# Value columns of the next layer's input projection computed tile by tile in the combination of the layer before it

## The chip, the cores and the metric

One core of a Trainium2 chip runs the whole program. TensorE (PE, with its weight loads shown as PEld) multiplies, VectorE (DVE), ScalarE (ACT) and GpSimd (POOL) work on the results, and SyncE (SP) issues transfers. The metric is the device time of one execution in microseconds, and the time of the kernel before is the median of three.

## What is computed

The reference is one inference step of a two-layer backbone over 640 tokens of width 1024: 128 context tokens and 512 latent tokens, so five tiles of 128. Each layer does

```python
h = rms_norm(x, norm1_g) * (1.0 + sc1) + sh1
qa, ia, fza, fzb, ga, qg, kg, vg, qw, kw, vw = split_proj(h @ w_in)
...
x = x + g1 * (jnp.concatenate([o_a, o_g, o_w], axis=-1) @ w_out)
h = rms_norm(x, norm2_g) * (1.0 + sc2) + sh2
x = x + g2 * moe(h, router_w, router_b, w_gate_up, w_down)
```

The change concerns `ia`, 256 of the 2560 columns of `h @ w_in`. They are the values that the gated recurrence of the layer reads. All arithmetic is in float32.

## The kernel before, in words

The program is written by hand: each stage is a block, and in it each engine has its own list of instructions, ordered as written, with semaphores between the engines. A block ends when all five engines have met at a barrier. For each layer the blocks are the projection, the attention with the recurrence, the output projection with the router, and the experts with the combination. The scale and shift of the second layer's norm are ready before the experts start, so the combination of the first layer (lines 1925 to 1992 and 2029 to 2057) already prepares the input of the second projection.

**The combination.** For each token tile t, POOL gathers two rows of expert results per token, DVE adds them and the residual, ACT squares the row (line 1978), POOL takes the power that gives the reciprocal root (line 1870), and ACT scales the tile (line 1984, semaphore `s_xn`). PE then turns the tile with eight transposes into the four-bank ring of PSUM banks 0 to 3 (line 1934), and ACT and DVE read four of the eight pieces each into `hT`, applying scale and shift (lines 1990 and 2054, semaphores `s_eva` and `s_ev`). From the third tile on, a tile's transposes wait for the evacuation of the tile two before it.

**The projection.** PE turns two cached key tiles (lines 623 and 624). Then follow the gate groups: six groups (`NTI`) of eight steps over the chunks k of the width, each step a 128x512 matmul for the latent tokens and a 128x128 one for the context (lines 634 and 635). ACT takes the sigmoids of each group, and for the last two DVE multiplies (lines 744 and 745, semaphore `s_qm`). Then PE goes through `items`: five `ia` groups of eight 128x256 matmuls (line 661), ten `glob` and `win` groups for queries and keys (lines 667 and 670), five `rest` groups (line 664). Item n writes PSUM bank n % 4; the first four wait for `s_qm`, later ones for the evacuation of the item four before them (`s_ze`). ACT copies every item out; for `ia` it copies into `va` (line 700). Between the items PE turns the finished query and key tiles into banks 4 and 5 (line 645). The trace writes every float32 matmul as two records, so an `ia` group of eight matmuls has sixteen.

**Loads.** The weights `W` are cut in five column blocks. `B_GATES` and `B_QI` (which holds the `ia` columns in its second half) of the next layer are loaded before the experts begin, while `B_GLOB`, `B_WIN` and `B_REST` share memory with the expert weights and are issued by SP at the start of the projection (line 607). `T` is a work area that every stage lays out anew: in the combination it holds gathered rows and scaled tiles, in the projection `va` and other results.

Of the kernel before, what the change touches and what calls it, by code (L numbers as in the profile page):

```python
# [14 lines left out]
ACT = mybir.ActivationFunctionType  # L15
# [4 lines left out]
KC = D // P  # L20
DEPTH = 2
NL = 4
NT = NL + 1
# [3 lines left out]
AW = AH * HD  # L27
# [31 lines left out]
def col(t, n=P):  # L59
    return slice(t * n, (t + 1) * n)  # L60


def program(nc, x_prompt, x_sample, cgk, cgv, cwk, cwv, state, c, c_ctx, mod_w, mod_b, norm1_g, norm2_g,
# [4 lines left out]
    with ctx:  # L68
# [17 lines left out]
        hT = sb("hT", [P, KC, TOK])  # L86
# [276 lines left out]
        def lsem(name):  # L363
            if name not in layer_sems:
                layer_sems[name] = lay_ctx.enter_context(nc.semaphore(name))
            return layer_sems[name]

        def clear(pool, names):
# [3 lines left out]
            for n in names:  # L372
                pool.sem_clear(layer_sems[n])

        for layer in range(DEPTH):


# [1 line left out]

            s_mv, s_w0, s_w1, s_w2, s_w3, s_w4 = (
                lsem(n) for n in ("mod_vec", "win_load0", "win_load1", "win_load2", "win_load3", "win_load4"))
            s_win = [s_w0, s_w1, s_w2, s_w3, s_w4]
# [155 lines left out]
            if layer == 0:  # L540
                with nc.Block() as block:
# [2 lines left out]
            s_tz, s_ta, s_qs, s_qm, s_gv, s_z, s_ze, s_zc, s_rd, s_rp, s_rot, s_tp, s_te, s_ct, s_cte, s_co, s_vo = (  # L544
                lsem(n) for n in ("gates_done", "gates_evac", "q_sigmoid", "q_gated", "gate_vec", "z_done", "z_evac",
                                  "qk_vec", "qk_mean", "qk_rstd", "rotated", "z_turned", "turned_evac", "cache_turned", "cache_evac", "ctx_stored", "ctx_v_stored"))
            s_hf = lsem("gates_multiplied")
            if layer == 0:
                front_sems = list(layer_sems)
            NTI = 6  # L550
            items = ([("ia", t) for t in range(NT)] + [(kind, t) for t in range(NT) for kind in ("glob", "win")]
                     + [("rest", t) for t in range(NT)])
            qk_items = [n for n, it in enumerate(items) if it[0] in ("glob", "win")]
            NQ = len(qk_items)
# [46 lines left out]
            with nc.Block() as block:  # L601
# [18 lines left out]
                @block.tensor  # L620
                def _(pe):
                    pe.wait_ge(s_ck, 2 * 16 * (layer + 1))
                    pe.transpose(PS[:, 4, 0:P], ck[:, 0, :], ident)
                    pe.transpose(PS[:, 4, P:2 * P], ck[:, 1, :], ident).then_inc(s_ct, 1)

                    for i in range(NTI):
                        b, c0 = (B_GATES, i) if i < 4 else (B_QI, i - 4)
                        if c0 == 0:
                            pe.wait_ge(s_win[b], 16)
                        if i >= 2:  # L630
                            pe.wait_ge(s_ta, i - 1)
                        for k in range(KC):
                            lhsT = wblk[:, b, k, col(c0)]
                            pe.matmul(PS[:, i % 2, :], lhsT, hT[:, k, P:TOK], start=(k == 0), stop=(k == KC - 1))  # L634
                            last = pe.matmul(PS[:, 2 + i % 2, 0:P], lhsT, hT[:, k, 0:P], start=(k == 0), stop=(k == KC - 1))  # L635
                        last.then_inc(s_tz, 1)

                    def turn(m):
                        pe.wait_ge(s_rot, m + 1)
                        if m == 0:  # L640
                            pe.wait_ge(s_cte, 1)
                        if m >= 2:
                            pe.wait_ge(s_te, m - 1)
                        for c in range(4):
                            last = pe.transpose(PS[:, 4 + m % 2, col(c)], rr[:, m % 2, c, :], ident)
                        last.then_inc(s_tp, 1)

                    turned = 0
                    for n, (kind, t) in enumerate(items):
                        if n < 4:  # L650
                            pe.wait_ge(s_qm, 1 + n % 2)
                        else:
                            pe.wait_ge(s_ze, n - 3)
                        b = {"ia": B_QI, "glob": B_GLOB, "win": B_WIN, "rest": B_REST}[kind]
                        if t == 0 and kind != "ia":
                            pe.wait_ge(s_win[b], 16 * len(blk_parts[b]))
                        for k in range(KC):
                            lhsT = hT[:, k, col(t)]
                            out = PS[:, n % 4, :]
                            if kind == "ia":  # L660
                                last = pe.matmul(out[:, 0:AW], lhsT, wblk[:, B_QI, k, AW:2 * AW], start=(k == 0),
                                                 stop=(k == KC - 1))
                            elif kind == "rest":
                                last = pe.matmul(out, lhsT, wblk[:, B_REST, k, :], start=(k == 0), stop=(k == KC - 1))  # L664
                            else:
                                w = wblk[:, b, k, :]
                                pe.matmul(out[:, 0:QW].rearrange("p (j v d) -> p j v d", v=KVH, j=G), lhsT,  # L667
                                          w[:, 0:QW].rearrange("p (v j d) -> p j v d", v=KVH, j=G),
                                          start=(k == 0), stop=(k == KC - 1), skip_group_check=True)
                                last = pe.matmul(out[:, QW:512], lhsT, w[:, QW:512], start=False, stop=(k == KC - 1),  # L670
                                                 skip_group_check=True)
                        last.then_inc(s_z, 1)
                        if turned < NQ and n >= qk_items[turned] + 2:
                            turn(turned)
                            turned += 1
                    for m in range(turned, NQ):
                        turn(m)

                @block.scalar
                def _(act):  # L680
                    act.wait_ge(s_ct, 1)
                    act.activation(kT[:, 0, TOK:KEYS], PS[:, 4, 0:P], ACT.Copy)
                    act.activation(kT[:, 1, TOK:KEYS], PS[:, 4, P:2 * P], ACT.Copy).then_inc(s_cte, 1)
                    for i in range(NTI):
                        act.wait_ge(s_tz, i + 1)
                        lat, ctx0 = PS[:, i % 2, :], PS[:, 2 + i % 2, 0:P]
                        if i < 4:
                            d, f = i // 2, i % 2
                            act.activation(QF[:, d, f, P:TOK], lat, ACT.Sigmoid)
                            act.activation(QF[:, d, f, 0:P], ctx0, ACT.Sigmoid)  # L690
                            act.activation(KK[:, d, f, P:TOK], lat, ACT.Sigmoid, scale=-1.0)
                            act.activation(KK[:, d, f, 0:P], ctx0, ACT.Sigmoid, scale=-1.0).then_inc(s_ta, 1)
                        else:
                            act.activation(QQ[:, i - 4, P:TOK], lat, ACT.Sigmoid)
                            act.activation(QQ[:, i - 4, 0:P], ctx0, ACT.Sigmoid).then_inc(s_qs, 1)
                    for n, (kind, t) in enumerate(items):
                        act.wait_ge(s_z, n + 1)
                        src = PS[:, n % 4, :]
                        if kind == "ia":
                            last = act.activation(va[:, t, :], src[:, 0:AW], ACT.Copy)  # L700
                        elif kind == "rest":
                            act.activation(ga[:, t, :], src[:, 0:AW], ACT.Sigmoid)
                            act.activation(vg[:, t, :], src[:, AW:AW + KVW], ACT.Copy)
                            last = act.activation(vw[:, t, :], src[:, AW + KVW:512], ACT.Copy)
                        else:
                            m = qk_items.index(n)
                            if m >= 2:
                                act.wait_ge(s_rot, m - 1)
                            last = act.activation(zr[:, m % 2, :, :].rearrange("p c n -> p (c n)"), src, ACT.Copy)
                        last.then_inc(s_ze, 1)  # L710
# [1111 lines left out]
            with nc.Block() as block:  # L1822
# [50 lines left out]
                def _(pe):  # L1873
# [38 lines left out]
                    def step(j, par, least):  # L1912

                        gate_up(j, par, least)
                        if least >= 1:
                            turn(j - 1, 1 - par, least - 1)
                        rows(j + 1, 1 - par, least + 1)
                        if least >= 1:
                            down(j - 1, 1 - par, least - 1)
                    rows(0, 0, 0)  # L1920
                    over_tiles(pe, step, 0)
                    last = load_last(pe)
                    turn(last, 0, 2)
                    down(last, 0, 2)
                    if layer + 1 < DEPTH:
                        for t in range(NT):
# [6 lines left out]
                            for k in range(KC):  # L1933
                                ins = pe.transpose(PS[:, 2 * (t % 2) + k // 4, col(k % 4)], xn_next[:, t, col(k)], ident)
                            ins.then_inc(s_tr, 1)

                @block.scalar
                def _(act):
# [185 lines left out]
```

## Time and profile before

| what | value |
|---|---|
| median of 3 runs | 1489.27 us (1488.67 to 1490.45) |
| the profiled execution | 1491.03 us, of which the traced span is 1489.2 us |
| PE busy | 1298.7 us, 87% of the span, 6682 matmul records |
| PE weight loads | 781.2 us, 52% |
| DVE, ACT, POOL busy | 633.4 us (43%), 348.3 us (23%), 218.9 us (15%) |

Busy time is what the profiler records for an instruction; the matmuls are pipelined, so each record is longer than the distance to the next one. For a stream of equal matmuls the distance from the start of one stream to the start of the next is the cost. The granted clock (PEclk) is the share of TensorE's full 2.4 GHz that was granted: 1.00 is 2.4 GHz and 0.50 is 1.2 GHz. "Idle before" in brackets names what ended the idle time ahead of an instruction.

### The profile page before, as it was taken

Reading aid. Unit: us, or ns where it says so; the run is one execution under the profiler, and the core shown is the slowest. Engines: PE = TensorE matmul, PEld = TensorE weight load, DVE = VectorE, ACT = ScalarE, POOL = GpSimd, SP = SyncE. Lnnn points to the kernel's source line nnn. Section 1 sums busy time; section 2 is a strip of 40 time slices with the busy share of each in tenths; the row PEclk is TensorE's granted clock in tenths of the full one; section 3 lists DMA queues with packets and bytes.
Section 4 is the critical chain, followed back from the end, with each engine's and each line's share of the span. In section 5 each row is a group of like instructions: output and inputs, shape, how many; then the busy total and the mean of one; then the engine's idle time right before and its main releaser. Section 6 shows DMA issues by size and latency. Waiting matters only on the chain. (4 is left out here: it accounts for less than half of the span.)

```text
span 1489.2 us, 18948 instructions
## 1 busy us (share of the span) xinstructions
PE 1298.7 (87%) x6682; PEld 781.2 (52%) x6683; DVE 633.4 (43%) x1312; ACT 348.3 (23%) x807; POOL 218.9 (15%) x197
## 2 busy tenths in 40 slices
PE   2999997799999899999659999779999966999980
PEld 1557754477744454544335776446775434454440
DVE  0111643677633523333351146257764343333335
ACT  3210002345511211111141000234552110111111
POOL 0000122531000011101020003064101001111004
PEclk9899999999999889999859999989999986999995
DMA  9610003547262689999452000353603224899945
GB/s 357 234 31 4 0 4 135 174 148 217 115 251 85 253 289 349 368 356 379 159 221 73 2 3 4 113 173 123 163 5 122 72 84 160 325 373 362 370 172 225
DMA packets 114570, 262.66 MB, mean 176 GB/s; under 512 B 10280, under 2 KB 19008, under 8 KB 114496
## 3 DMA queue, kind: packets, MB, share of 16 engines
q1 hardware_dynamic: 100816, 211.85, 40.4%
q0 software_dynamic: 8064, 29.36, 5.2%
q10 hardware_dynamic: 5616, 20.45, 3.4%
q8 instruction: 47, 0.77, 0.2%
q14 instruction: 27, 0.22, 0.0%
HBM read 230.38 MB, written 34.41 MB: 178 GB/s over the span
## 5 line engine op out<-in xcount | busy, mean ns | idle before, releaser
L1890 PE MATMUL PS<-W,T 128*128 128x512 f32 x544 | 243.2, 601 | 4.5 <-ACT T L1943 4.5
L1890 PEld LDWEIGHTS PS<-W,T 128*128 128x128 f32 x544 | 104.7, 193 | 136.1 <-issue 130.3
L667 PE MATMUL PS<-W,hT 128*128 128x384 f32 x320 | 129.8, 487 | 0.0
L1908 PE MATMUL PS<-W,T 128*128 128x512 f32 x272 | 125.9, 607 | 1.3 <-ACT T L1967 1.3
L2014 DVE TENSOR_TENSOR T<-PS,T 128x256 f32<-128x256 f32 x34 | 14.4, 425 | 217.4 <-ACT T L1954 217.4
L1522 PE MATMUL PS<-W 128*128 128x512 f32 x240 | 106.5, 594 | 0.0
L634 PE MATMUL PS<-hT,W 128*128 128x512 f32 x192 | 101.1, 609 | 0.0
L1450 POOL DMA_INDIRECT T<-h_rows,T x36 | 42.1, 1171 | 367.9 <-PE PS L1880 315.3
L1954 ACT ACTIVATE T<-PS 128x256 f32<-128x256 f32 x34 | 13.0, 383 | 312.2 <-PE PS L1890 312.2
L670 PEld LDWEIGHTS PS<-W,hT 128*128 128x128 f32 x320 | 60.9, 190 | 42.3
L1908 PEld LDWEIGHTS PS<-W,T 128*128 128x128 f32 x272 | 50.2, 195 | 52.7 <-issue 52.7
L1522 PEld LDWEIGHTS PS<-W 128*128 128x128 f32 x240 | 44.2, 190 | 49.1 <-issue 49.1
L1069 PE MATMUL PS<-W 64*128 64x128 f32 x560 | 46.3, 303 | 26.9 <-DVE hT L1306 22.5
L664 PE MATMUL PS<-W,hT 128*128 128x512 f32 x160 | 69.7, 593 | 0.0
L1008 PE MATMUL PS<-T 64*128 64x128 f32 (+3 forms) x480 | 64.4, 381 | 3.2 <-PEq L601 2.1
L1028 PE MATMUL PS<-cst,T 128*128 128x128 f32 x432 | 61.9, 285 | 5.1 <-ACT T L1147 5.1
L1306 DVE COPY_PREDICATED hT<-levelmask,PS 128x1024 f32<-128x1024 uint8 (+1 forms) x48 | 53.4, 1112 | 30.0 <-PE PS L1069 20.4
L1043 PE MATMUL PS<-T 128*64 128x128 f32 x864 | 62.9, 287 | 0.0
L635 PEld LDWEIGHTS PS<-hT,W 128*128 128x128 f32 x192 | 37.3, 194 | 47.5 <-issue 47.5
L2001 DVE SCALAR_TENSOR_TENSOR T<-PS,T 128x1024 f32<-128x1024 f32 x34 | 43.6, 1284 | 43.2 <-PE PS L1908 43.2
L670 PE MATMUL PS<-W,hT 128*128 128x128 f32 x320 | 61.5, 274 | 0.0
L718 POOL TENSOR_TENSOR small<-small,minus_half 128x8 f32<-128x8 f32 x10 | 16.4, 1638 | 300.2 <-DVE small L767 300.2
(287 smaller groups left out, 1989.2 us busy)
## 6 DMA issues: line engine op xcount, KB each, us to landing
W<-in_w_gate_up SPq DMA_DIRECT2D x34, 2048.0 KB, 12.9
W<-in_mod_w SPq DMA_DIRECT2D x19, 2048.0 KB, 8.2
W<-in_w_down SPq DMA_DIRECT2D x34, 1024.0 KB, 10.7
y_rows<-T ACTq DMA_DIRECT2D x34, 512.0 KB, 8.8
W<-in_w_in SPq DMA_DIRECT2D x8, 2048.0 KB, 14.9
T<-gate_lines SPq DMA_DIRECT2D x16, 512.0 KB, 7.1
y_rows<-cst SPq DMA_DIRECT2D x1, 7680.0 KB, 33.4
T<-in_mod_w SPq DMA_DIRECT2D x3, 2048.0 KB, 13.8
```

The source lines that it names most:

```text
L634: pe.matmul(PS[:, i % 2, :], lhsT, hT[:, k, P:TOK], start=(k == 0), stop=(k == KC - 1))
L664: last = pe.matmul(out, lhsT, wblk[:, B_REST, k, :], start=(k == 0), stop=(k == KC - 1))
L667: pe.matmul(out[:, 0:QW].rearrange("p (j v d) -> p j v d", v=KVH, j=G), lhsT, w[:, 0:QW].rearrange("p (v j d) -> p j v d", v=KVH, j=G), st ...
L670: last = pe.matmul(out[:, QW:512], lhsT, w[:, QW:512], start=False, stop=(k == KC - 1), skip_group_check=True)
L1008: last = pe.matmul(PS[:, bank, at * P:(at + m) * P], qT[kv_rows, wnd, j, col(t)], kT[kv_rows, wnd, kt * P:(kt + m) * P], start=True, stop= ...
L1028: last = pe.transpose(PS[:, bank, col(at)], pr[wnd][:, col(kv * len(keys) + n)], ident)
L1043: last = pe.matmul(PS[64 * kv:64 * kv + 64, 5, col(wnd)], v[:, kt, kv * HD:(kv + 1) * HD], src[:, col(kv * len(keys) + n)], start=(n == 0) ...
L1069: last = pe.matmul(out, KM[lv % 2][rows_r, f * TOK + t * P:f * TOK + t * P + P], both_ways(QD[rows_r].rearrange("p d f n -> p d (f n)"), a ...
L1306: dve.copy_predicated(Am[:, tiles[0]:tiles[0] + m, :, :].rearrange("p t (r f) n -> p t r (f n)", r=2), levelmask[:, lv:lv + 1, :].to_broad ...
L1522: pe.matmul(PS[:, 4 + b, :], oall[:, t, col(k)], wout[:, k, half(b)], start=(k == 2), stop=False)
L1890: last = pe.matmul(PS[:, 2 + par, :], hgT[:, par, k, :], w[:, k, :], start=(k == 0), stop=(k == KC - 1))
L1908: last = pe.matmul(PS[:, 6 + b, :], haT[:, par, col(f)], w[:, f, col(b, 512)], start=(f == 0), stop=(f == 1))
```

## The change

In the combination of the first layer PE now computes the `ia` columns of the second layer, tile by tile, behind the transposes of the following tile, and leaves the results in PSUM: tiles 0 and 1 in bank 6, tiles 2 and 3 in bank 7, tile 4 in bank 5. In the projection of the second layer the five `ia` items are left out; ACT copies the five results from PSUM to `va` before its work on the gates. The first layer is as before.

```diff
+        def values_ahead(t):
+            return PS[:, 5, 0:AW] if t == NT - 1 else PS[:, 6 + t // 2, AW * (t % 2):AW * (t % 2) + AW]
...
+            s_via = lsem("values_ahead")
...
-            s_hf = lsem("gates_multiplied")
+            s_hf, s_vie = lsem("gates_multiplied"), lsem("values_ahead_evac")
...
-            items = ([("ia", t) for t in range(NT)] + [(kind, t) for t in range(NT) for kind in ("glob", "win")]
+            items = (([("ia", t) for t in range(NT)] if layer == 0 else []) + [(kind, t) for t in range(NT) for kind in ("glob", "win")]
                      + [("rest", t) for t in range(NT)])
...
                         if m == 0:
                             pe.wait_ge(s_cte, 1)
+                        if m == 1 and layer > 0:
+                            pe.wait_ge(s_vie, 1)
...
                     act.activation(kT[:, 1, TOK:KEYS], PS[:, 4, P:2 * P], ACT.Copy).then_inc(s_cte, 1)
+                    if layer > 0:
+                        act.wait_ge(s_via, NT)
+                        for t in range(NT):
+                            last = act.activation(va[:, t, :], values_ahead(t), ACT.Copy)
+                        last.then_inc(s_vie, 1)
...
+                    def next_values(t):
+                        pe.wait_ge(s_eva, t + 1)
+                        pe.wait_ge(s_ev, t + 1)
+                        if t == 0:
+                            pe.wait_ge(s_win[B_QI], 16)
+                        for k in range(KC):
+                            ins = pe.matmul(values_ahead(t), hT[:, k, col(t)], wblk[:, B_QI, k, AW:2 * AW],
+                                            start=(k == 0), stop=(k == KC - 1), skip_group_check=True)
+                        ins.then_inc(s_via, 1)
...
                             for k in range(KC):
                                 ins = pe.transpose(PS[:, 2 * (t % 2) + k // 4, col(k % 4)], xn_next[:, t, col(k)], ident)
                             ins.then_inc(s_tr, 1)
+                            if t >= 1:
+                                next_values(t - 1)
+                        next_values(NT - 1)
```

**PE, end of the first layer's combination and start of the second projection, before** (L1934 are the transposes; `norm1_scaled` is `s_xn`, `norm1_evac` and `norm1_evac_act` are `s_ev` and `s_eva`, `cache_k_loaded` the load of the cached keys):

```order
L1934 MATMUL PS<-cst,T 128x128 [waits norm1_scaled]
L1934 MATMUL PS<-cst,T 128x128 x7
L1934 MATMUL PS<-cst,T 128x128 [waits norm1_evac,norm1_evac_act,norm1_scaled]
...
L1822 UNCONDITIONAL_BRANCH
L620 UNCONDITIONAL_BRANCH [waits barrier_Pool_Activation_PE_DVE_SP_release]
L623 MATMUL PS<-cst,small 128x128 [waits cache_k_loaded]
```

**The same place now** (lines of the changed kernel: L1955 are the transposes, L1937 the value columns; `win_load1` is the load of `B_QI`):

```order
L1955 MATMUL PS<-cst,T 128x128 [waits norm1_scaled]
L1955 MATMUL PS<-cst,T 128x128 x7
L1937 MATMUL PS<-W,hT 128x256 [waits win_load1,norm1_evac,norm1_evac_act]
L1937 MATMUL PS<-W,hT 128x256 x7
L1955 MATMUL PS<-cst,T 128x128 [waits norm1_evac,norm1_evac_act,norm1_scaled]
L1955 MATMUL PS<-cst,T 128x128 x7
...
L1937 MATMUL PS<-W,hT 128x256 [waits norm1_evac,norm1_evac_act]
L1937 MATMUL PS<-W,hT 128x256 x7
L1833 UNCONDITIONAL_BRANCH
L624 UNCONDITIONAL_BRANCH [waits barrier_Pool_Activation_PE_DVE_SP_release]
L627 MATMUL PS<-cst,small 128x128 [waits cache_k_loaded]
```

Eight matmuls of 128x256 now stand behind the transposes of each tile from the second on, a tile late, and two such groups behind those of the last, ahead of the barrier.

**ACT, start of the second projection, before** (L682 and L683 copy the cached keys, L689 and L690 are the first gate sigmoids):

```order
L682 ACTIVATE T<-PS 128x128 [waits cache_turned]
L683 ACTIVATE T<-PS 128x128
L689 ACTIVATE T<-PS 128x512 [waits gates_done]
L690 ACTIVATE T<-PS 128x128
```

**The same place now** (L688 and L689 copy the cached keys, L693 is new, L700 and L701 are the sigmoids; `values_ahead` is `s_via`):

```order
L688 ACTIVATE T<-PS 128x128 [waits cache_turned]
L689 ACTIVATE T<-PS 128x128
L693 ACTIVATE T<-PS 128x256 [waits values_ahead]
L693 ACTIVATE T<-PS 128x256 x4
L700 ACTIVATE T<-PS 128x512 [waits gates_done]
L701 ACTIVATE T<-PS 128x128
```

The five copies of value tiles, which stood behind the gate groups, now stand ahead of them.

## Rows read from the trace of the kernel before

**Rows 1.** PE in order of time, first combination to second projection (start, length, both us)

```profile
755.50 4.05 PE L1934 MATMUL PS<-cst,T 128*128 128x128 f32 x16 [20.15 <-ACT T L1984]
761.14 1.97 PE L1934 MATMUL PS<-cst,T 128*128 128x128 f32 x8 [1.59 <-ACT T L1984]
...
767.03 1.97 PE L1934 MATMUL PS<-cst,T 128*128 128x128 f32 x8 [0.46 <-ACT T L1984]
...
770.86 0.45 PE L623 MATMUL PS<-cst,small 128*128 128x128 f32 x1 [1.85 <-PEq L1822]
```

**Rows 2.** ACT in order of time: evacuations of the first and the last tile

```profile
757.51 1.50 ACT L1990 ACTIVATE hT<-PS,modc,scale 128x128 f32<-128x128 f32 x4
...
769.04 1.50 ACT L1990 ACTIVATE hT<-PS,modc,scale 128x128 f32<-128x128 f32 x4 [0.67 <-PE PS L1934]
```

**Rows 3.** DVE in order of time: evacuations of the first two tiles

```profile
757.99 1.36 DVE L2054 TENSOR_SCALAR hT<-PS,scale,modc 128x128 f32<-128x128 f32 x4
...
761.72 1.36 DVE L2054 TENSOR_SCALAR hT<-PS,scale,modc 128x128 f32<-128x128 f32 x4
```

**Rows 4.** PE in order of time, second projection: gates, value columns, first query group

```profile
771.31 1.92 PE L634 MATMUL PS<-hT,W 128*128 128x512 f32 x2
...
773.44 1.56 PE L634 MATMUL PS<-hT,W 128*128 128x512 f32 x2
...
775.06 1.02 PE L634 MATMUL PS<-hT,W 128*128 128x512 f32 x2
...
776.14 1.02 PE L634 MATMUL PS<-hT,W 128*128 128x512 f32 x2
...
824.82 17.43 PE L661 MATMUL PS<-W,hT 128*128 128x256 f32 x80
842.09 0.81 PE L667 MATMUL PS<-W,hT 128*128 128x384 f32 x2
```

**Rows 5.** Busy by stretch: PE, PEld, DVE, ACT, POOL; PEclk; DMA share; GB/s

```profile
510.00:518.00 8.00, 8.00 (x41) 2.95 (x40) 7.17 (x29) 0.60 (x1) 0.00 (x0) 0.50 1.01 380
755.50:770.50 15.00, 9.85 (x40) 7.84 (x40) 11.65 (x27) 14.33 (x30) 1.92 (x4) 0.50 0.10 38
771.00:773.00 2.00, 2.00 (x4) 0.98 (x5) 0.00 (x0) 0.45 (x2) 0.00 (x0) 0.50 0.45 79
775.00:777.00 2.00, 2.00 (x9) 1.05 (x8) 0.00 (x0) 0.00 (x0) 0.00 (x0) 1.00 1.04 404
800.00:825.00 25.00, 25.00 (x94) 14.02 (x94) 4.03 (x8) 2.67 (x8) 0.00 (x0) 1.00 0.00 1
824.82:842.09 17.27, 17.27 (x83) 15.23 (x81) 0.89 (x2) 2.30 (x6) 0.00 (x0) 1.00 0.00 1
842.00:914.00 72.00, 72.00 (x347) 51.05 (x346) 34.10 (x83) 5.76 (x10) 8.19 (x5) 1.00 0.01 3
```

**Rows 6.** PE in order of time, experts of both layers: transposes, and gate matmuls cold and warm

```profile
532.50 8.65 PE L1890 MATMUL PS<-W,T 128*128 128x512 f32 x16 [1.11 <-ACT T L1943]
...
698.46 1.04 PE L1880 MATMUL PS<-cst,T 128*128 128x128 f32 x8
699.33 3.60 PE L1908 MATMUL PS<-W,T 128*128 128x512 f32 x8
702.76 7.03 PE L1890 MATMUL PS<-W,T 128*128 128x512 f32 x16
...
1251.15 9.43 PE L1890 MATMUL PS<-W,T 128*128 128x512 f32 x16 [1.11 <-ACT T L1943]
```

**Rows 7.** ACT in order of time, second projection: last key copy, first gate sigmoid

```profile
771.73 0.27 ACT L683 ACTIVATE T<-PS 128x128 f32<-128x128 f32 x1
781.75 0.60 ACT L689 ACTIVATE T<-PS 128x512 f32<-128x512 f32 x1 [9.76 <-PE PS L635]
```

**Rows 8.** Line 700, copies of value columns in both layers (ns min/median/max)

```profile
L700 ACT ACTIVATE T<-PS x10: 383/383/386, 111.8 to 842.3; 128x256 f32<-128x256 f32 x10
```

**Rows 9.** DVE in order of time, second projection: end of the second query gating

```profile
826.42 0.28 DVE L745 TENSOR_TENSOR T<-T,PS 128x128 f32<-128x128 f32 x1
```

## The prediction

> **What bounds the kernel now.** I read the table of busy stretches first, then PE in order of time through the end of the first layer's combination and through the second projection, then ACT and DVE over the same stretch. The stretches show two places of opposite kind. In the second projection PE is the bound: it is busy 17.27 us of 17.27 in the value columns and 72.00 of 72 in the query and key groups behind them, at a granted clock of 1.00, while DVE and ACT are busy less than half of that [rows 5]. What leaves PE's list there leaves the path. In the combination PE is not the bound: its transposes come in rounds of eight, each waiting for ACT to scale a tile [rows 1], and ACT is busy 14.33 us of 15 [rows 5]. The clock there is at its low level, 0.50 (1.2 GHz), all along. The reader should see how little room the idle time gives: from the end of the second round (755.50 + 4.05 = 759.55) to the first instruction of the projection (770.86) there are 11.3 us, and three rounds of 1.97 us lie in them.
>
> **What is removed.** The 40 value matmuls of the second layer, 80 records, run from 824.82 to 842.09 [rows 4]: 17.27 us, 3.45 us a tile, with no gap, at full clock. The next groups need nothing that this stretch gave time for (below, among the rivals), so I take the whole 17.27 us off the projection. The five copies to `va` that ACT made between them lay beside PE and free nothing.
>
> **What is added in the combination.** The same 40 matmuls, same shape, same operands. I follow PE's new list from the first value group. It stands behind the second round of transposes, which ends at 759.55 [rows 1], and needs tile 0 evacuated: ACT is done at 757.51 + 1.50 = 759.01 [rows 2], DVE at 757.99 + 1.36 = 759.35 [rows 3]. So it starts at about 759.6. From there PE has five groups, 17.27 us at full clock, and three rounds of transposes. At full clock eight transposes take 0.87 us (698.46 to 699.33) [rows 6] instead of 1.97, so 2.61 us. That is 19.9 us, and PE would be through at 779.5 even at full clock, where ACT used to end the stage at 769.04 + 1.50 = 770.54 [rows 2]. PE becomes the bound of this stage.
>
> Does anything make PE wait in between? The second group needs DVE's evacuation of tile 1, done at 761.72 + 1.36 = 763.08 [rows 3]; the first group ends at 763.05 at the earliest. Each later group waits for a tile whose transposes ended one whole group earlier, at least 3.45 us, and an evacuation takes 1.50 us. The later rounds move back (the last from 767.03 to about 773), and ACT's scaling of the last tile moves with them, since on ACT's list it stands behind the evacuation of the third; but that scaling is then needed a group later too. I cost these waits at nothing, with 1.5 to 2 us of cover each; without it each would cost at most that much.
>
> **The clock at the start of the groups.** No row shows this shape beginning at the low clock, so I bound it by three other cold starts. The first expert group of each layer takes 8.65 and 9.43 us where the same sixteen records take 7.03 warm: 1.6 and 2.4 us lost [rows 6]. The first two steps of the second projection take 3.75 us (771.31 to 775.06), and one warm step takes 1.08 (to 776.14): 1.6 us lost [rows 4], with the clock at 0.50 and then at 1.00 [rows 5]. I take 2.0 us, the middle. The lower end is 0, if the transposes ahead of the group already raise the clock; the upper end is 3.45 us, the whole first group at half speed. For the lower end there is a rule: the Trainium skill, "TensorE: Matmul & The Clock Gate", Part 4, says that a transpose in transpose mode does not count as PE activity in the way a matmul does. The trace agrees as far as it goes: five rounds of transposes pass at 0.50 [rows 5]. By the rule alone the loss is counted from the first value matmul, as in my sum; without it the sum would be 2.0 us lower.
>
> So PE is through at 779.5 + 2.0 = 781.5. From the last instruction of the stage to PE's first of the next took 770.86 - 770.54 = 0.3 us [rows 1, 2]; I keep that and get 781.8, which is 10.9 us later than 770.86.
>
> **What else moves at the start of the projection.** PE comes from dense work across a gap of some 0.3 us, so I expect the gates to start at the full clock and take the 1.6 us of the old cold start as regained. The cold start is thus moved rather than added. ACT's five copies take 5 x 0.383 = 1.9 us [rows 8] ahead of the gate sigmoids, where ACT now idles 9.76 us, from 772.0 to 781.75 [rows 7]: nothing. PE's new wait before its second turn of query tiles (bank 5) is over long before, as that turn comes after all gate groups. No transfer is added, and none moves in its queue: SP's loads at the start of the projection and POOL's list keep their order and shift with the barrier.
>
> **Sum.** +10.9 - 1.6 - 17.27 = **-7.9 us** (to a tenth, from 10.94). Everything behind the projection starts at its barrier and moves with it. Against the profiled execution's 1491.03 us that is 1483.1 us. That execution lies 1.8 us above the median of 1489.27 us, so for the median I predict **1481.4 us**, 0.5% faster. About 0.2%, 3.0 us, is what a measurement of this kernel can tell from no change.
>
> **Rivals.**
> *The clock is up at once.* No cold loss in the combination: -9.9 us, 1479.4 us. For it: PE has 4.05 us of transposes in a row just before [rows 1]. Against it: those same rounds left the clock at 0.50.
>
> *Cold twice.* The barrier and the two small key transposes let the clock fall, and the gates lose their 1.6 us again: -6.3 us, 1483.0 us. Against it: the gap is 0.3 us, and all cold starts in the rows come behind longer idle times or weak work. With the dearest cold start of 3.45 us it would be -4.9 us, 1484.4 us.
>
> *Slower: the clock never rises in the combination.* All groups then run at half speed: 34.5 us, three rounds of 1.97 us, 5.9 us; PE is through at 759.6 + 40.4 = 800.0, the projection starts 29.5 us late and as cold as before, and the change costs 29.5 - 17.3 = +12.2 us, 1501.5 us. For it: the stage runs at 0.50 from end to end, and a PE that is occupied is not enough, since from 510 to 518 it shows 8.00 us busy of 8 at 0.50, on narrow matmuls [rows 5]. A page speaks for it too: the Trainium skill, "TensorE: Matmul & The Clock Gate", Part 1, under "A second HAM failure mode", describes PE's clock swinging where matmul groups are cut by short idles. Against it: this very shape ran 17.27 us at 1.00 [rows 5], and the groups follow each other with only 0.87 us of transposes between them and no idle that I find. It decides when the low clock lasts about 20 us in this stage, since each microsecond of it costs half; one group at the low clock is 6.9 us.
>
> *Nothing is hidden.* If some wait held the value groups until the last transposes (767.03 + 1.97 = 769.0), PE would be through at 769.0 + 17.27 + 2.0 = 788.3, the projection 17.7 us late, and the whole would give -1.1 us, 1488.2 us, no change. The order of PE's list and the evacuation times speak against it.
>
> *The cover of the value columns was needed.* The first query group now follows the gates at once, 52.4 us after the projection's start (824.82 - 770.86 - 1.6). Its weights are issued at that start; there is no transfer left from 800 on [rows 5], 29 us after it, so 23 us remain. The second query group needs the gating that ends at 826.42 + 0.28 = 826.70 [rows 9], 1.9 us after the gates, and one query group, which has 512 columns a step against 256, lasts longer than the 3.45 us of a value group. If a wait here ate all of the saving, 17.3 us would come back: 1498.7 us, slower.
>
> **How the numbers follow.** Forecast with one cold start 70%, clock up at once 12%, cold twice 10%, nothing hidden 2%, clock never up 3%, cover needed 3%. The first three give the range: from 1479.2, a little under the case without any cold loss, to 1484.5, cold twice at the dearest start. Faster by over 0.2%: the first three and part of the sixth, 0.93. Within 0.2%: 0.03. Slower: 0.04.
>
> **What would show it.** In the changed profile the value groups should start near 759.6, sit between the rounds, and end near 781.5, with ACT and DVE idle at the end of the stage instead of PE. The granted clock should be 0.50 into the first group and 1.00 after it, and still 1.00 at the first gates, whose first steps should be 1.08 us apart. The first query group should follow the last gate group without a gap. Transposes of the last three rounds should take 0.87 us. The prediction is wrong if the groups show idle PE between them, if the clock falls within the stage, or if PE waits ahead of the first or second query group.

## The result, and the profile after

The changed kernel took 1478.99 us (median of 4, 1475.75 to 1479.93) beside 1489.86 us for the kernel before (median of 4). The ratio on record, which is worked out over the executions and is not the quotient of these medians (0.9927), is 0.9919, with a 95% interval of 0.9903 to 0.9935; all ratios below are of this kind. Forecast were 1481.4 us, 7.9 us less; measured are 10.9 us less, just below the range. Three later comparisons of the same kernel, told below, gave 0.9942, 0.9937 and 0.9947.

The profiled execution, 1479.93 us, first as a whole: PE is busy 7 us less, though it has as many matmul records as before.

```profile
span 1478.1 us, 18958 instructions
PE 1291.6 (87%) x6682; PEld 776.6 (53%) x6683; DVE 634.0 (43%) x1312; ACT 347.9 (24%) x807; POOL 220.2 (15%) x197
```

PE in order of time, from the first transposes of the combination to the first query group (start, length, both us); it answers to [rows 1, 4]. L1955 are the transposes, L1937 the value groups, L627 the key transposes, L638 and L639 the gates, L673 the first query group.

```profile
754.93 1.97 PE L1955 MATMUL PS<-cst,T 128*128 128x128 f32 x8 [20.40 <-ACT T L2008]
757.45 1.97 PE L1955 MATMUL PS<-cst,T 128*128 128x128 f32 x8 [0.55 <-ACT T L2008]
759.21 4.00 PE L1937 MATMUL PS<-W,hT 128*128 128x256 f32 x16
763.05 1.04 PE L1955 MATMUL PS<-cst,T 128*128 128x128 f32 x8
763.92 3.62 PE L1937 MATMUL PS<-W,hT 128*128 128x256 f32 x16
...
772.58 7.07 PE L1937 MATMUL PS<-W,hT 128*128 128x256 f32 x32
779.98 0.30 PE L627 MATMUL PS<-cst,small 128*128 128x128 f32 x1 [0.33 <-PEq L1833]
...
780.23 1.02 PE L638 MATMUL PS<-hT,W 128*128 128x512 f32 x2
...
781.31 1.02 PE L638 MATMUL PS<-hT,W 128*128 128x512 f32 x2
...
831.93 0.38 PE L639 MATMUL PS<-hT,W 128*128 128x128 f32 x2
832.15 0.81 PE L673 MATMUL PS<-W,hT 128*128 128x384 f32 x2
```

Rounds and groups alternate with no idle PE; the third round takes 0.87 us (763.05 to 763.92); the first gate steps are 1.08 us apart (780.23 to 781.31), so warm; and the first query group follows the last gate at once. Only the first value group differs from the forecast by more than 0.2 us: 759.21 to 763.05 is 3.84 us, which is 0.38 us more than the 3.46 us of the next, warm one (763.92 to 767.38), where 2.0 were taken. The granted clock is 0.50 through both rounds of transposes ahead of it, 0.90 on average over the group, and 1.00 from 763.05 on.

The three stages as stretches (columns as in [rows 5]): the combination from its first transposes, the second projection, the second attention.

```profile
754.93:779.98 25.05, 24.17 (x120) 21.15 (x121) 11.40 (x27) 14.50 (x30) 2.90 (x4) 0.90 0.06 22
779.98:941.55 161.57, 160.50 (x634) 96.83 (x635) 54.84 (x115) 18.66 (x53) 16.90 (x9) 1.00 0.12 42
941.55:1123.52 181.97, 154.43 (x1560) 115.59 (x1560) 124.20 (x296) 85.09 (x215) 52.83 (x48) 0.97 0.37 118
```

The same three of the kernel before:

```profile
755.50:770.86 15.36, 9.85 (x41) 7.88 (x41) 11.65 (x27) 14.38 (x30) 1.92 (x4) 0.50 0.09 37
770.86:951.49 180.63, 179.56 (x714) 113.11 (x715) 54.88 (x115) 19.19 (x53) 16.90 (x9) 0.99 0.11 38
951.49:1134.83 183.34, 156.33 (x1559) 116.91 (x1560) 123.98 (x296) 85.08 (x215) 52.83 (x48) 0.96 0.37 117
```

The combination became 9.7 us longer and PE's (24.17 of 25.05 busy), the projection 19.1 us shorter. That is -9.4 us. The second attention, whose instructions the change doesn't touch, is 1.4 us shorter in this pair of profiles.

ACT's five copies fill time that it had free: they are through 7 us before the first gate sigmoid.

```profile
780.76 1.50 ACT L693 ACTIVATE T<-PS 128x256 f32<-128x256 f32 x5
789.08 0.60 ACT L700 ACTIVATE T<-PS 128x512 f32<-128x512 f32 x1 [6.83 <-PE PS L639]
```

### The profile page after: what moved, and what is told of

Read it like the earlier page. It is cut to its first block and busy times, and to the rows that moved or that the text cites. A ratio compares the mean times of both kernels' runs of the same rounds, so it can differ in the third digit from the quotient of the medians.

```text
span 1478.1 us, 18958 instructions
## 1 busy us (share of the span) xinstructions
PE 1291.6 (87%) x6682; PEld 776.6 (53%) x6683; DVE 634.0 (43%) x1312; ACT 347.9 (24%) x807; POOL 220.2 (15%) x197
## 5 line engine op out<-in xcount | busy, mean ns | idle before, releaser
L673 PE MATMUL PS<-W,hT 128*128 128x384 f32 x320 | 129.8, 487 | 0.0
L638 PE MATMUL PS<-hT,W 128*128 128x512 f32 x192 | 99.5, 600 | 0.0
L1317 DVE COPY_PREDICATED hT<-levelmask,PS 128x1024 f32<-128x1024 uint8 (+1 forms) x48 | 53.4, 1112 | 29.6 <-PE PS L1080 19.9
L639 PEld LDWEIGHTS PS<-hT,W 128*128 128x128 f32 x192 | 36.8, 191 | 46.7 <-issue 46.7
```

The source lines that it names most:

```text
L1317: dve.copy_predicated(Am[:, tiles[0]:tiles[0] + m, :, :].rearrange("p t (r f) n -> p t r (f n)", r=2), levelmask[:, lv:lv + 1, :].to_broad ...
```

## The experiments

Theory A: the transposes ahead of the first value group already raise the clock, so the group's cold start is always cheap. Its rival B: the loss is a draw between nothing and 3.45 us, the whole group at half speed, and the first profile drew low.

**The two kernels again.** No edit.

> The changed kernel once more, for a second look at its cold start. In the first profile the first value group lost 0.4 us to the low clock (759.21 to 763.05, 3.84 us where a warm group takes 3.46), not the 2.0 us that were forecast. Theory A, the transposes ahead of the group already raise the clock: the group takes under 4.5 us again and the end of the second projection stands about 9.4 us earlier than before. Theory B, the loss is a draw from 0 to 3.45 us and the first profile drew low: the group takes anything from 3.5 to 6.9 us, most likely 5 or more. Time: A 1479 us, ratio 0.992; B 1480 to 1482 us.

> The kernel before once more, to see how far its stages move from one execution to the next with nothing changed. If the 1.1 us by which the changed kernel gained beyond its second projection is a matter of where the clock happens to fall in the second attention, this profile shows the low clock there in other stretches than the first one did and the attention's length differs by up to about 1 us; if the change did it, the attention of layer 2 repeats to within 0.2 us. Time: ratio 1.000, within 0.002.

> The changed kernel a third time, as the measure for the one above and for the spread. Theory A: the first value group loses under 1 us again; the combination from its first transposes to the projection takes 25.0 to 25.7 us (15.4 to 15.7 before), the second projection 161.6 us (180.6 before); the second attention takes 182 us with 10.2 us of low clock in it, 183.5 with 13.7 us and 185.5 with 20.5 us, whichever comes. Time: 9.3 us less than before from the two stages, ratio 0.9938, and up to 2 us to either side by the attention.

> The changed kernel a fourth time, on the same chip as the one above. First value group under 1 us of loss, 25.0 to 25.7 us from the first transposes to the projection, second projection 161.57 us; ratio 0.994.

Measured: the changed kernel 0.9942 (0.9922 to 0.9963), 0.9937 (0.9920 to 0.9955) and 0.9947 (0.9929 to 0.9966); the kernel before against itself 1.0004 (0.9991 to 1.0016). The stages by the profiles, in us, with the granted clock over the first value group and in the attention:

| profile | combination | loss of the first value group, clock | projection | attention, clock |
|---|---|---|---|---|
| before | 15.36 | | 180.63 | 183.34, 0.96 |
| before, again | 15.71 | | 180.69 | 182.89, 0.97 |
| changed | 25.05 | 0.38, 0.90 | 161.57 | 181.97, 0.97 |
| changed, again | 25.66 | 0.89, 0.81 | 161.56 | 185.42, 0.94 |
| changed, third | 25.21 | 0.55, 0.86 | 161.57 | 185.40, 0.94 |
| changed, fourth | 25.22 | 0.69, 0.85 | 161.57 | 185.43, 0.94 |

The dearest cold start of the four, in order of time on PE, and the attention of the same execution:

```profile
760.28 4.51 PE L1937 MATMUL PS<-W,hT 128*128 128x256 f32 x16 [0.33 <-issue]
764.63 1.04 PE L1955 MATMUL PS<-cst,T 128*128 128x128 f32 x8
```

```profile
943.12:1128.54 185.42, 158.54 (x1559) 117.74 (x1560) 123.52 (x296) 85.14 (x215) 52.85 (x48) 0.94 0.36 116
```

The loss is 0.4 to 0.9 us in all four, and it is the clock's: the group's length times the missing share of the clock gives it to within 0.07 us (3.84 x 0.10 = 0.38; 4.35 x 0.19 = 0.83). A group of five us or more, which B held likeliest, did not come here. The attention, though, ranges over 3.5 us with the clock that it happens to get. Single executions of the changed kernel ran from 1475.75 to 1487.30 us. The first comparison is the lucky end; the four ratios average 0.9936, 9.5 us.

The record has the mean granted clock of every execution, and it shows the luck. Over the 23 executions of the changed kernel the time falls by 1.0 us for each 0.001 of clock (correlation -0.98). The first comparison's four have 0.945 to 0.949, the 19 later ones 0.938 to 0.945, and a straight line through the 19 puts the four at 1478.6 us on average, where 1478.4 us were measured.

**Removal alone.** Neither value items in the second projection nor groups in the combination. ACT still copies what stands in PSUM, without a wait, so the second layer's values are not computed.

```diff
-                        act.wait_ge(s_via, NT)
...
-                            if t >= 1:
-                                next_values(t - 1)
-                        next_values(NT - 1)
```

> The removal alone: the second layer has no value items in its projection, and the combination computes no value groups; what is copied to the value tiles of the second layer is whatever stands in PSUM, so the second layer's recurrence is not computed on its values. Both theories: the second projection is 17.3 us shorter on PE, starts cold as before, and nothing waits ahead of the first query group: 1489.5 - 17.3 = 1472.2 us, ratio 0.9884. If a wait shows there (the rival that the value columns covered something), less than 17.3 us is gained.

Measured: 1472.82 us, 0.9867 (0.9846 to 0.9888), where 0.9884 was expected. PE at the end of the gates, and the projection as a stretch:

```profile
824.07 0.38 PE L639 MATMUL PS<-hT,W 128*128 128x128 f32 x2
824.29 0.81 PE L673 MATMUL PS<-W,hT 128*128 128x384 f32 x2
```

```profile
770.55:933.69 163.14, 162.07 (x634) 97.67 (x635) 54.80 (x115) 18.66 (x53) 16.89 (x9) 0.99 0.12 42
```

The query group follows without a wait, and the stage is 17.5 us shorter than before, 0.2 us of them by a cheaper cold start: the value columns covered nothing.

**Addition alone.** Groups in the combination, and the second projection computes its own as before.

```diff
-            items = (([("ia", t) for t in range(NT)] if layer == 0 else []) + ...
+            items = (([("ia", t) for t in range(NT)]) + ...
...
-                    if layer > 0:
-                        act.wait_ge(s_via, NT)
-                        for t in range(NT):
-                            last = act.activation(va[:, t, :], values_ahead(t), ACT.Copy)
-                        last.then_inc(s_vie, 1)
...
-                        if m == 1 and layer > 0:
-                            pe.wait_ge(s_vie, 1)
```

> The addition alone: the combination computes the value groups as in the changed kernel, but the second projection still computes its own and nobody reads those made ahead. The second projection should start 9.7 us later than before and win back 1.8 us at its warm start, so +7.9 us: 1497.4 us, ratio 1.0053. Theory A: the first group takes under 4.5 us here too. Theory B: anything from 3.5 to 6.9 us, and the time moves with it by up to 3 us.

Measured: 1497.6 us, 1.0050 (1.0034 to 1.0065).

```profile
753.62:779.10 25.48, 24.63 (x121) 21.20 (x121) 11.70 (x27) 14.61 (x30) 1.91 (x4) 0.89 0.08 33
779.10:957.94 178.84, 177.77 (x715) 112.04 (x716) 54.81 (x116) 19.21 (x53) 16.90 (x9) 1.00 0.11 38
```

The addition costs 10.1 us in the combination and wins back 1.8 us in the projection, whose clock is now up from its first step. The two halves add up to the change: -17.5 + 10.1 - 1.8 = -9.2 us by the stages, beside the -9.4 us above.

**Do transposes raise the clock?** The kernel before, with transposes of a constant while PE idles ahead of the combination: 72 directly behind the experts, then 28 that wait until DVE has added the first rows.

```diff
+                        for n in range(72):
+                            pe.transpose(PS[:, 4, col(n % 4)], cst[:, C_WIN:C_WIN + P], ident)
```

```diff
+                        pe.wait_ge(s_cm, 1)
+                        for n in range(28):
+                            pe.transpose(PS[:, 4, col(n % 4)], cst[:, C_WIN:C_WIN + P], ident)
```

> The kernel before, with 72 transposes of a constant tile into a free PSUM bank in the time in which PE idles ahead of the first tile's transposes of the combination (about 735 to 755); the result is the same. It asks whether transposes alone raise the clock. Theory A, they do: the granted clock is 1.00 before the 72 are through, and the later ones stand 0.11 us apart instead of 0.25. Rival, the page's rule taken strictly: the clock stays at 0.50 while only transposes run, 72 of them take about 17.7 us, and what raised the clock early in the changed kernel was something else. Time: ratio 1.000 within 0.002 in both cases.

> The kernel before, with 28 transposes of a constant tile that begin only when DVE has added the first gathered rows, some 13 us after PE's last matmul and 7 us ahead of the first real transposes, so that they start at the low clock; the result is the same. The run before this one showed that transposes hold a clock that is up (72 of them at 0.11 us each, at 1.00); this one asks whether they raise one that is down. Theory A, they do: the granted clock reaches 1.00 while only transposes have run, at the latest among the first two real rounds, and the transposes go from 0.25 us apart to 0.11. Rival, they hold but don't raise: 0.50 throughout, 28 take 6.9 us, and the small loss of the first value group has another cause. Time: ratio 1.000 within 0.002.

Measured: 0.9985 (0.9972 to 0.9997) and 0.9986 (0.9975 to 0.9997). The 72 came while the clock was still up from the experts, so they told less than they were meant to: they ran 0.11 us apart, and the clock stayed at 1.00 through 8 us of nothing else. It was down again (0.50) when the rounds came, and the projection started cold, so these stages show no cause for the 0.15% of this run: a difference of that size is not to be read as an effect.

```profile
734.33 8.02 PE L1927 MATMUL PS<-cst 128*128 128x128 f32 x72
```

```profile
741.00:742.30 1.30, 1.30 (x13) 1.11 (x11) 0.00 (x0) 0.00 (x0) 0.99 (x2) 1.00 0.71 161
```

The 28 started cold. Stretches within them and after, then PE in order of time:

```profile
746.00:748.00 2.00, 1.98 (x10) 1.98 (x11) 1.99 (x2) 0.74 (x1) 1.70 (x2) 0.50 1.00 389
750.50:752.20 1.70, 1.70 (x9) 1.36 (x7) 1.67 (x3) 1.14 (x3) 0.90 (x2) 0.55 0.91 299
752.60:756.00 3.40, 2.19 (x16) 1.72 (x16) 2.96 (x5) 3.40 (x9) 0.73 (x2) 1.00 0.60 245
```

```profile
746.02 6.18 PE L1928 MATMUL PS<-cst 128*128 128x128 f32 x28 [13.23 <-DVE T L2038]
752.67 1.10 PE L1937 MATMUL PS<-cst,T 128*128 128x128 f32 x8 [0.46 <-ACT T L1987]
```

The 28 stand 0.22 us apart, the low clock's distance, almost to their end; then the clock goes from 0.50 to 1.00, when PE has done nothing but transposes for 6 us, and the next round of eight is warm (1.10 us long instead of 1.97). That is theory A's premise, shown. The projection of this kernel starts warm and takes 178.84 us, 1.8 us less than before.

**Filling the idle time with matmuls.** 36, then 20 matmuls of 128x512 ahead of the first transposes, in the changed kernel and in the one before.

```diff
+                        for n in range(36):
+                            pe.matmul(PS[:, 4, :], ident, cst[:, 0:512], start=True, stop=True)
```

> The changed kernel, with 36 matmuls of 128x512 on constants into a free PSUM bank ahead of the combination's first transposes, so that PE comes to them warm; the result is the same. Theory A: the first two rounds of transposes take 0.87 us instead of 1.97, the first value group takes 3.46 us, with no loss (0.4 to 0.9 us in three profiles without the extra matmuls), and starts 0.2 to 0.9 us earlier after the first transposes, when tile 0 is evacuated: about 1 us less than the changed kernel, ratio 0.992 to 0.994. If the clock falls again before the first transposes come, nothing changes.

> The kernel before, with the same 36 matmuls of 128x512 on constants ahead of the combination's first transposes; the result is the same. It asks what of the gain is the clock's alone. If the clock then holds through the combination and into the second projection, the projection wins its cold start of 1.6 to 1.8 us and the stage before it up to 1 us: ratio 0.998. If transposes at this density don't hold it, the projection starts cold again and the ratio is 1.000 within 0.001.

> The changed kernel with 20 matmuls of 128x512 on constants ahead of the combination's first transposes instead of the 36 that overran (each is two records of 0.43 us, so 36 took 31 us, and 20 take 17.2 us and end 3 us before the first transposes); the result is the same. Theory A: the first rounds take 0.87 us, the first value group loses nothing, and from the first transposes to the projection the stage takes 24.1 to 24.6 us instead of 25.0 to 25.7: ratio to the kernel before 0.993. If the clock falls in the gap of 3 us, it is the changed kernel again.

> The kernel before with the same 20 matmuls ahead of the first transposes; the result is the same. With 36 of them, which overran, the rounds of transposes that followed held the clock up to the projection, which started warm. If 20 do the same without overrunning, the projection wins its cold start of 1.6 to 1.8 us and the stage up to 0.3 us: ratio 0.9985 to 0.999. If the clock falls within the stage: 1.000.

Measured: 36 in the changed kernel 0.9985 (0.9975 to 0.9995), in the kernel before 1.0050 (1.0034 to 1.0067); 20 in the changed kernel 0.9949 (0.9933 to 0.9965), in the kernel before 0.9995 (0.9983 to 1.0006). With 36 I had counted one record a matmul where there are two; they ran 31 us and put the first transposes off by some 10 us. The projection of the kernel before starts warm behind the 36 and cold behind the 20. PE with 36 in the changed kernel:

```profile
735.06 31.06 PE L1948 MATMUL PS<-cst 128*128 128x512 f32 x72
765.96 1.91 PE L1957 MATMUL PS<-cst,T 128*128 128x128 f32 x16
768.59 3.72 PE L1937 MATMUL PS<-W,hT 128*128 128x256 f32 x16 [0.72 <-ACT hT L2016]
772.15 1.04 PE L1957 MATMUL PS<-cst,T 128*128 128x128 f32 x8
```

This miss answers the question best: with the clock up (1.00 over the group), the first value group takes 3.56 us, 0.1 over a warm one. The loss in the others is the clock's. With 20, PE idles 3.11 us ahead of the first round, and that round is cold again (1.97 us):

```profile
734.69 17.33 PE L1948 MATMUL PS<-cst 128*128 128x512 f32 x40
755.13 1.97 PE L1957 MATMUL PS<-cst,T 128*128 128x128 f32 x8 [3.11 <-ACT T L2010]
```

**Two attempts at a better version.** The changed kernel with the 28 transposes; and with the 20 matmuls and tile 0 evacuated earlier on ACT and DVE. Of the second, the parts that move the evacuation: ACT squares a row behind it from i = 3 on, and DVE evacuates tile 0 between two additions.

```diff
-                        if 1 <= i <= NT:
+                        if 1 <= i <= NT and not late:
...
+                        if 1 <= i <= NT and late:
+                            square_row(i - 1)
...
                             dve.tensor_tensor(ya, ya, yb, ALU.add).then_inc(s_cm, 1)
+                            if early:
+                                evac_row(0)
```

> The changed kernel with the 28 transposes of a constant tile ahead of the first real ones, released by DVE's first addition, so that the clock is up and stays up into the first round; the result is the same. Theory A: both first rounds take 0.87 us, the first value group takes 3.46 us and starts as soon as tile 0 is evacuated, 4.0 us after the first transposes or a little earlier; from the first transposes to the projection 23.8 to 24.5 us, against 25.05, 25.66 and 25.21 in the three profiles of the changed kernel; ratio to the kernel before 0.993. If the group still loses 0.4 to 0.9 us with the clock up, the loss was not the clock's and theory A falls.

> The changed kernel with the 20 matmuls and with tile 0 evacuated earlier: ACT scales tile 1 and evacuates tile 0 before it squares tile 2, and DVE evacuates tile 0 between its two additions for tile 3; the result is the same. PE is the bound from the first value group on, so what starts that group earlier is won: about 0.9 us more than with the 20 matmuls alone, 23.3 to 23.8 us from the first transposes to the projection, ratio 0.9925. If PE then waits for a scaled tile instead, the gain is smaller and the trace shows idle PE ahead of the third round.

Measured: 0.9938 (0.9921 to 0.9956), no different from the changed kernel, and 0.9974 (0.9962 to 0.9986), worse than it (28.05 us from the first transposes to the projection, where the four profiles above have 25.3). PE with the 28 transposes:

```profile
745.88 4.72 PE L1949 MATMUL PS<-cst 128*128 128x128 f32 x28 [12.86 <-DVE T L2062]
753.33 1.09 PE L1958 MATMUL PS<-cst,T 128*128 128x128 f32 x8 [2.73 <-ACT T L2011]
755.86 1.97 PE L1958 MATMUL PS<-cst,T 128*128 128x128 f32 x8 [1.44 <-ACT T L2011]
757.62 4.36 PE L1937 MATMUL PS<-W,hT 128*128 128x256 f32 x16
```

The 28 raised the clock earlier this time and so ended earlier; PE idled 2.73 us, the first round was still warm, the second cold, and the group lost 0.74 us (761.82 less 757.62 is 4.20 us). So it did not test what it was meant to. With the earlier evacuation:

```profile
755.34 1.09 PE L1957 MATMUL PS<-cst,T 128*128 128x128 f32 x8 [3.16 <-ACT T L2012]
757.87 1.97 PE L1957 MATMUL PS<-cst,T 128*128 128x128 f32 x8 [1.44 <-ACT T L2012]
759.63 5.72 PE L1937 MATMUL PS<-W,hT 128*128 128x256 f32 x16
765.19 1.04 PE L1957 MATMUL PS<-cst,T 128*128 128x128 f32 x8
767.18 3.69 PE L1937 MATMUL PS<-W,hT 128*128 128x256 f32 x16 [0.95 <-DVE hT L2065]
```

The first group starts no earlier, 4.29 us after the first transposes, since the second round stands ahead of it on PE's list; it loses 2.1 us (5.56 less 3.46); and PE now waits 0.95 us for DVE ahead of the next group. The clock over this group is 0.62, and 5.56 x 0.38 is 2.1 again. The loss of a cold start is thus not always under 1 us. Nor does PE's work right ahead of the group explain the difference: with the 28 transposes it is the same, a warm round, a pause of 1.44 us and a cold round, and the loss there was 0.74 us. PE's lists differ only further back, in the filler and in the pause behind it (2.73 and 3.16 us). So the "always" of theory A falls, and theory B is not ruled out: of the eight profiles in which the group starts cold, seven lost 0.4 to 0.9 us and one 2.1 us.

## Why the prediction was right or wrong

**Right:** the removal (17.27 us forecast; 17.5 less in the removal alone, with nothing waiting behind it); PE as the new bound of the combination; no wait between the groups; transposes of 0.87 us; the projection starting warm (1.8 us regained, 1.6 forecast). The rivals on the slower side fell with these: the clock rose within the first group, and no cover was missed.

**Wrong:** the step "I take 2.0 us, the middle", for the cold start of the value groups. It measured 0.38, 0.89, 0.55 and 0.69 us, 0.63 on average: the clock rose within the group, and early in it. From the first transposes to the projection the sum had 4.1 + 19.9 + 2.0 + 0.3 = 26.3 us. The four profiles average 25.3: about 4.3 to the group's start, 19.9, 0.6, and 0.5 to the next stage. Against the 15.36 and 15.71 of the kernel before the combination thus cost 9.7 us more instead of 10.9, and with the projection's 19.1 the change is worth 9.4 us instead of 7.9. The rival "the clock is up at once" was nearer than the forecast.

A reading beside the sum was wrong too: 1.97 us is the record's length of a round at the low clock, and the distance that goes with the 0.87 us is 1.76 us (757.45 to 759.21). Only the rival in which the clock never rises is priced with it.

I had taken the 2.0 from cold starts of other shapes [rows 4, 6], and let stand with it the Trainium skill, "TensorE: Matmul & The Clock Gate", Part 4, by which a transpose does not count as a matmul does. The runs speak against that rule here: 28 transposes alone took the clock from 0.50 to 1.00, and 72 held it. So the 4 us of transposes ahead of the group [rows 1] can have begun the rise. That they are what makes this cold start cheap is not shown: no kernel started the groups cold with no transposes ahead, and two things speak for caution. The earlier evacuation lost 2.1 us behind two rounds as well, one warm and one cold. And a round of eight stands ahead of the first expert group too, whose cold start lost 1.6 us [rows 6]; in the kernel before:

```profile
529.45 1.94 PE L1880 MATMUL PS<-cst,T 128*128 128x128 f32 x8 [1.42 <-PEq L1460]
```

The size of the loss is measured; what sets it stays open.

The rest of the first comparison's 10.9 us, some 1.5 us, is luck: its executions got a higher granted clock than the later ones, and the times follow the clock. The profiles place differences of that size, of either sign, in the second attention, where the clock's share goes from 0.94 to 0.97. My range had no term for it. By the average of the four ratios the time is 1479.8 us, inside the range and 1.6 us under the forecast.

## What to carry to other kernels

Work moved into a stage pays only for the idle time of the engine there: once PE has none left, each further microsecond moved is a microsecond added, so count the stage as PE's own list at full clock and compare it with the old end. A cold start moved into that list is paid there and regained at the next stage's start; price it as a range (here 0.4 to 0.9 us in most profiles, 2.1 us in one) and not by a cold start of another shape. Filling an engine's idle time to keep its clock up needs the filler to reach up to the work: one that ended 3 us early was worth nothing, and one that overran by some 10 us made the changed kernel about 7 us slower (0.9985 beside 0.9936).

## What the runs showed that I had not expected

Float32 transposes alone raised TensorE's clock (0.50 to 1.00 in 6 us, after which they stand 0.11 us apart instead of 0.22) and held it (8.0 us at 1.00). Even rounds of eight with pauses between them did: with the 28 transposes ahead of the unchanged combination the clock fell among the rounds and was back at 1.00 before the projection, with only transposes on PE. Stretches of that run, around the fourth round and after the fifth:

```profile
761.00:764.00 3.00, 1.97 (x8) 1.57 (x8) 1.36 (x5) 3.00 (x7) 0.39 (x1) 0.50 0.02 5
...
766.00:767.70 1.70, 0.00 (x0) 0.00 (x0) 1.35 (x4) 1.48 (x4) 0.00 (x0) 1.00 0.00 0
```

In the kernel before, the same rounds at nearly the same distances passed at 0.50 to the end [rows 1, 5]; what decides between the two I leave open.

And an untouched stage, the second attention, took 182.0 to 185.4 us from one execution of the same kernel to the next, a difference of a third of the whole effect that was to be measured. Why its clock differs between executions no run here shows.
